# Splitting the causal pooling between GpSimd and VectorE, and a later place for the last swish

### What is the reference?

```python
h = rmsnorm(x, ln_mix)
z = h @ w_in                                  # q | k | v | g | pu | gate logits
ret = retention_chunkwise(rotary(q), rotary(k), v)          # 4 heads, chunks of 128 tokens
y_ret = (silu(g) * groupnorm(ret) * gn_gain) @ w_ret_up
# pooling: 4 groups of 128 channels, windows w = 2, 4, 8, 16
p[group] = windowsum(u, w) / min(t + 1, w) - u              # causal, along the tokens
y_pool = (p @ pool_w * pool_scale) @ w_pool_up
x = x + (sigmoid(gA) * y_ret + sigmoid(gB) * y_pool) @ w_o
x = x + relu(rmsnorm(x) @ w_up) ** 2 @ w_down
out = rmsnorm(x)
```

### What does the change do?

GpSimd makes the window sums alone and signals each with `s_win`; one `scalar_tensor_tensor` on VectorE scales and subtracts (`pooled`), at eight fixed places of VectorE's program (`POOL_AT`). GpSimd's next sums wait for it before they overwrite a buffer, and ScalarE's copies of the pool channels wait for it too. On GpSimd the load of chunk 14 and the sums of group 2 now stand ahead of `group_rstd(s, 5)`, and `group_rstd(s, 6)` behind the sums of group 3. The last swish moves from the `gt` step ahead of the merge to behind the second merge block.

```diff
+WIN_FIRST = (0, 1, 1, 0)
+WIN_LAST = (0, 0, 1, 1)
+POOL_AT = {("pu", 0, 0, 2): (0, 0), ("ga", 1, 0, 0): (0, 1), ("ga", 1, 0, 3): (0, 2), ("ga", 1, 1, 3): (0, 3),
+           ("pu", 0, 1, 2): (1, 0), ("ga", 2, 0, 0): (1, 1), ("ga", 2, 0, 3): (1, 2), ("ga", 2, 1, 3): (1, 3)}
...
+                        if kind == "pu" and 2 * s + half > 0:
+                            act.wait_ge(s_pbf, 8 * s + 4 * half + cb - 3)
...
-                elif kind == "gt" and i == NTB - 2:
-                    swish(s, NTB - 1)
...
+            def pooled(s, half, g):
+                total = ptmp[WIN_LAST[g]]
+                dve.wait_ge(s_win, 8 * s + 4 * half + g + 1)
+                first = 16 if s == 0 and half == 0 else 0
...
+                dve.scalar_tensor_tensor(out=pbf[:, g, half * HT + first:(half + 1) * HT], in0=total[:, 16 + first:528],
+                                         scalar=invcnt[:, g, 15:16], in1=uh[:, g, 16 + first:528], op0=ALU.mult,
+                                         op1=ALU.subtract).then_inc(s_pbf, 1)
...
+                        if (kind, i, half, cb) in POOL_AT:
+                            pooled(s, *POOL_AT[kind, i, half, cb])
...
+                        if half == 0 and cb == 1:
+                            swish(s, NTB - 1)
...
-            def pooling(s, half, g):
+            def window_sums(s, half, g):
+                n = 8 * s + 4 * half + g
                 src = uh[:, g, :]
-                dst_ = pbf[:, g, half * HT:(half + 1) * HT]
                 pool.wait_ge(*free("pu", s, 0, half, g))
+                if n > 0:
+                    pool.wait_ge(s_win, n)
+                if n > 1 and g == 1:
+                    pool.wait_ge(s_pbf, n - 1)
                 for lv in range(g + 1):
...
+                    dst = ptmp[(WIN_FIRST[g] + lv) % 2]
+                    if lv == 1:
+                        pool.wait_ge(s_pbf, n)
...
-                chain(pool.tensor_tensor(out=other[:, 16:528], in0=src[:, 16:528], in1=iw, op=ALU.mult))
-                ins = pool.tensor_tensor(out=dst_, in0=other[:, 16:528], in1=uh[:, g, 16:528], op=ALU.subtract)
...
                 load(s, 12, 13)
                 group_rstd(s, 4)
-                pooling(s, 1, 0)
-                pooling(s, 1, 1)
+                window_sums(s, 1, 0)
+                window_sums(s, 1, 1)
+                window_sums(s, 1, 2)
+                load(s, 14)
                 group_rstd(s, 5)
-                pooling(s, 1, 2)
-                load(s, 14)
+                window_sums(s, 1, 3)
                 group_rstd(s, 6)
-                pooling(s, 1, 3)
                 group_rstd(s, 7)
                 load(s, 15)
```

More of the change, by code:

```diff
@@ L216, in build_program @@
         s_gn, s_agg, s_rstd, s_nmr, s_idn = sem("s_gn"), sem("s_agg"), sem("s_rstd"), sem("s_nmr"), sem("s_idn")
-        s_pl, s_pbf, s_carry = sem("s_pl"), sem("s_pbf"), sem("s_carry")
+        s_pl, s_pbf, s_carry, s_win, s_fx = sem("s_pl"), sem("s_pbf"), sem("s_carry"), sem("s_win"), sem("s_fx")
         s_mix = sem("s_mix")
@@ L313, in load_mix_row @@
                 sp.wait_ge(s_carry, 2 * s)
+                sp.wait_ge(s_pbf, 8 * s)
                 sp.dma_start(out=mix_row, in_=rows_d[:, 3072:4096].rearrange("p (a c) -> p a c", a=2)).then_inc(l_mix, 16)
@@ L852, in step @@
                         swish(s, i - 1)
+            def pooled(s, half, g):
+                total = ptmp[WIN_LAST[g]]
+                dve.wait_ge(s_win, 8 * s + 4 * half + g + 1)
+                first = 16 if s == 0 and half == 0 else 0
+                if first:
+                    dve.tensor_tensor(out=fx, in0=total[:, 16:32], in1=invcnt[:, g, :], op=ALU.mult).then_inc(s_fx, 1)
+                    dve.wait_ge(s_fx, g + 1)
+                    dve.tensor_tensor(out=pbf[:, g, 0:16], in0=fx, in1=uh[:, g, 16:32], op=ALU.subtract)
+                dve.scalar_tensor_tensor(out=pbf[:, g, half * HT + first:(half + 1) * HT], in0=total[:, 16 + first:528],
+                                         scalar=invcnt[:, g, 15:16], in1=uh[:, g, 16 + first:528], op0=ALU.mult,
+                                         op1=ALU.subtract).then_inc(s_pbf, 1)
             def mix(s, half, cb):
@@ L986, in pooling @@
                     lo = 2 * sh - 1
-                    dst = ptmp[lv % 2]
-                    chain(pool.tensor_tensor(out=dst[:, lo:528], in0=src[:, lo:528], in1=src[:, lo - sh:528 - sh], op=ALU.add))
-                    src = dst
-                other = ptmp[(g + 1) % 2]
-                iw = invcnt[:, g, 15:16].broadcast_to([128, 512])
-                chain(pool.tensor_tensor(out=other[:, 16:528], in0=src[:, 16:528], in1=iw, op=ALU.mult))
-                ins = pool.tensor_tensor(out=dst_, in0=other[:, 16:528], in1=uh[:, g, 16:528], op=ALU.subtract)
[L994 to L999, removed]
+                    dst = ptmp[(WIN_FIRST[g] + lv) % 2]
+                    if lv == 1:
+                        pool.wait_ge(s_pbf, n)
+                    ins = pool.tensor_tensor(out=dst[:, lo:528], in0=src[:, lo:528], in1=src[:, lo - sh:528 - sh], op=ALU.add)
+                    if lv == g:
+                        ins.then_inc(s_win, 1)
+                    else:
+                        chain(ins)
+                    src = dst
                 if g == 3:
@@ L1041, in gpsimd_program @@
                 load(s, 11)
-                pooling(s, 0, 0)
+                window_sums(s, 0, 0)
                 group_rstd(s, 2)
-                pooling(s, 0, 1)
-                pooling(s, 0, 2)
+                window_sums(s, 0, 1)
+                window_sums(s, 0, 2)
                 group_rstd(s, 3)
-                pooling(s, 0, 3)
+                window_sums(s, 0, 3)
                 load(s, 12, 13)
                 group_rstd(s, 4)
-                pooling(s, 1, 0)
-                pooling(s, 1, 1)
+                window_sums(s, 1, 0)
+                window_sums(s, 1, 1)
+                window_sums(s, 1, 2)
+                load(s, 14)
                 group_rstd(s, 5)
-                pooling(s, 1, 2)
-                load(s, 14)
+                window_sums(s, 1, 3)
                 group_rstd(s, 6)
-                pooling(s, 1, 3)
                 group_rstd(s, 7)
```

### Where does the old version spend its time?

The page is one execution under the profiler, slowest core; times in us unless marked ns, Lnnn a source line. Parts: engine busy times, 40 slices in busy tenths (PEclk is TensorE's granted clock), DMA queues, the critical chain, the costliest instruction groups (busy, mean ns, idle before and its releaser), DMA issues.

```text
span 1893.4 us, 27080 instructions; the slowest of 8 cores (1890.9 to 1893.4 us)
## 1 busy us (share of the span) xinstructions
PE 1849.1 (98%) x9032; PEld 866.6 (46%) x9032; DVE 835.0 (44%) x1510; ACT 624.2 (33%) x1124; POOL 624.2 (33%) x805
## 2 busy tenths in 40 slices
PE   5999999999999999999999999999999999999998
PEld 2454444444445544444444544444444444444443
DVE  5534561344653455223554445423366344633325
ACT  3265133122426504222233541422222553241122
POOL 2527523122053751222104574222302366321120
PEclk9999999999999999999999999999999999999999
DMA  8974674474866467547676557646668545753442
GB/s 190 163 129 71 164 145 73 84 139 85 190 103 109 90 145 145 86 65 139 108 169 114 84 103 176 114 70 109 122 138 142 95 91 86 156 90 53 81 67 89
DMA packets 128821, 216.28 MB, mean 114 GB/s; under 512 B 97904, under 2 KB 97904, under 8 KB 112176
## 3 DMA queue, kind: packets, MB, share of 16 engines
q0 software_dynamic: 18512, 134.49, 43.2%
q1 hardware_dynamic: 110176, 80.07, 16.7%
HBM read 304.70 MB, written 17.83 MB: 170 GB/s over the span
## 4 chain that ended last, share of the span: by engine, by line
PE 88%; POOL 7%; issue 2%; DVE 1%; DMA 1%; ACT 1%; POOLq 0%; DVEq 0%; SPq 0%; ACTq 0%
PE ps L406 86%; POOL ptmp L988 3%; POOL pbf L993 1%; POOL ptmp L992 1%; POOL stat L967 1%; PE ps L412 1%; DMA cfs<-cf 1%; DMA ring<-wall 1%; DVE stat L818 0%; PE ps L462 0%; ACT ps L630 0%; PE ps L454 0%; PE ps L453 0%; PE ps L441 0%; DVE mem L756 0%
## 5 line engine op out<-in xcount | busy, mean ns | idle before, releaser
L406 PE MATMUL ps<-ring,hT 128*128 128x512 bf16 x2048 | 452.5, 380 | 1.6 <-DMA ring<-wall 1.4
L406 PE MATMUL ps<-sgh,ring 128*128 128x512 bf16 x2048 | 445.3, 379 | 0.0
L406 PE MATMUL ps<-ring,mem 128*128 128x512 bf16 x2048 | 444.0, 379 | 0.0
L782 DVE TENSOR_TENSOR gx<-ps,gx 128x512 f32<-128x512 f32 x320 | 219.4, 689 | 222.9 <-PE ps L406 222.7
L406 PEld LDWEIGHTS ps<-ring,mem 128*128 128x128 bf16 x2048 | 200.3, 98 | 241.7
L406 PEld LDWEIGHTS ps<-sgh,ring 128*128 128x128 bf16 x2048 | 200.0, 98 | 238.7
L406 PEld LDWEIGHTS ps<-ring,hT 128*128 128x128 bf16 x2048 | 199.3, 98 | 235.0 <-issue 4.7
L705 ACT ACTIVATE scr<-ps 128x512 f32<-128x512 f32 x256 | 152.9, 597 | 457.2 <-PE ps L406 457.2
L406 PE MATMUL ps<-hT,ring 128*128 128x512 bf16 x1280 | 296.7, 380 | 4.4 <-ACT uh L683 4.4
L1020 POOL DMA_DIRECT2D ring<-wall x125 | 72.1, 577 | 607.3 <-PE ps L406 588.9
L927 DVE TENSOR_TENSOR mem<-scr 128x512 bf16<-128x512 f32 x128 | 88.6, 692 | 353.1 <-ACT scr L705 353.1
(11 more groups left out here) (89 smaller groups left out, 1381.6 us busy)
## 6 DMA issues: line engine op xcount, KB each, us to landing
ring<-wall POOLq DMA_DIRECT2D x125, 1024.0 KB, 11.2
gx<-x SPq DMA_DIRECT2D x40, 512.0 KB, 7.5
out<-gx SPq DMA_DIRECT2D x31, 512.0 KB, 3.7
vzx<-x SPq DMA_DIRECT2D x24, 512.0 KB, 8.1
ring<-wpf POOLq DMA_DIRECT2D x3, 1024.0 KB, 7.0
cst<-ang SPq DMA_DIRECT2D x4, 512.0 KB, 15.1
rows<-rows SPq DMA_DIRECT2D x3, 512.0 KB, 14.7
uh<-rows SPq DMA_DIRECT2D x3, 512.0 KB, 22.0
```

Source lines behind the costliest of these rows:

```text
L406: ins = pe.matmul(out, lhsT=lhsT, rhs=rhs, start=i == 0, stop=i == len(pairs) - 1)
L782: dve.tensor_tensor(out=x_, in0=bank(*name)[:], in1=x_, op=ALU.add).then_inc(free(*name)[0], 1)
```

### How long did it take before?

| what | value |
|---|---|
| time, median of 3 runs | 1901.35 us (1899.79 to 1902.21) |
| the profiled execution's own time | 1894.96 us |
| its span | 1893.4 us |
| TensorE busy | 1849.1 us (98%) |
| VectorE, ScalarE, GpSimd busy | 835.0, 624.2, 624.2 us |
| TensorE busy in 20 us of the second stage, 652 to 672 us | 17.73 us |
| TensorE busy in 75 us of the first stage, 130 to 205 us | 67.91 us |
| granted clock from 130 to 205, from 205 to 283, from 283 to 565 us | 0.96, 0.97, 1.00 |
| GpSimd, one `group_rstd`, four short instructions (644.35 to 646.28 us) | 1.93 us |

### What was expected?

The prediction took TensorE to bound the kernel, 1849.1 us busy of 1893.4. Its terms, 18 + 2 + 4 - 13 = 11 us more, rounded down to 9, gave 1910 us, 8 times in 10 between 1896 and 1920.

### Faster or slower?

Change in run time: +0.48%.

| what | before | after |
|---|---|---|
| time, median of 4 runs | 1901.09 us (1899.79 to 1902.21) | 1910.29 us (1908.94 to 1914.55) |
| ratio | | 1.0048, 95% interval 1.0036 to 1.006 |
| the profiled execution's own time | 1894.96 us | 1914.55 us, the longest of the four |
| its span, and the spans of the 8 cores | 1893.4 us, 1890.9 to 1893.4 | 1912.9 us, 1903.1 to 1912.9 |
| TensorE busy | 1849.1 us | 1856.5 us |

The change makes the kernel slower by half a per cent. GpSimd gave up 73 us of work and VectorE took on 29, and neither number says what happened to the time. Between the median cores of the two profiled executions it is 15.3 us (1892.1 and 1907.4).

A forecast was written before the change was run, and what follows sets the result against it.

The forecast's parts named there:

- The late swish and the relief of GpSimd remove about 13 us of waits: TensorE's idle time near the pooling: removing most of it saves about 2.5 us a stage, perhaps 5 in the first, 12 to 13 in all.
- VectorE's wait for the last sums holds an o step for 4.5 us in every stage, 18 in all: Second half of each stage: chunk 14's load delays the sums, VectorE's pooled call and the swish; TensorE stands 4.5 us, 18 in all.
- An o step one block earlier may lose 0.5 us, 2 in all: The o step one block before the one held 4.5 us: it may lose 0.5 us, 2 us in all.
- The clock costs 4 us: Granted clock after TensorE's long stalls: about 1 us lost for each stall, 4 us in all.
- Rounded down by 2 us, since VectorE may come through sooner: The summed loss of 11 us was rounded down to 9, since VectorE may come through sooner than added up.

### Why was the prediction nearly right, and where it was not?

The main cause of the slower kernel is an order on GpSimd that VectorE inherits. In the second half of each stage GpSimd now sits out the wait of a weight load (6.20 us in the second stage) before it makes the reciprocal roots and the last window sums; VectorE, in order, stands 9.31 us in the call that needs these sums; and behind that call, after a state update, stands the swish that frees the PSUM banks which the next o step of TensorE (the matmuls of the retention's output) claims. That step stands 5.19 us, and over the four stages TensorE waits 25.9 us for such swishes. With the one load moved behind the sums the kernel took 1885.8 to 1886.5 us instead of 1910.3, with VectorE's call alone moved later 1885.4 to 1886.1. In both the clock, which had fallen after the stalls, came back too, to 0.999 or more on every core.

- *The late swish and the relief of GpSimd remove about 13 us of waits.* Right: the waits at the merge (6.5 us), for the folded weights (4.4) and for the copies of the pool channels (4.4) are gone, 15.3, and one new wait for ScalarE of 1.6 came in the first stage. The late swish alone brought 10.9 of them: by itself it made the kernel 16 us faster.
- *VectorE's wait for the last sums holds an o step for 4.5 us in every stage, 18 in all.* The chain and the sum were right, the parts less so: 2.73, 5.19, 4.90 and 4.90 us, 17.7 together.
- *An o step one block earlier may lose 0.5 us, 2 in all.* This is the term that was mis-sized most: 1.9 us in each stage and once 0.7, 8.2 in all. The same thing happens there on a smaller scale: the loads of chunks 12 and 13 stand ahead of group_rstd 4 and the first sums of the half. With these two loads behind the sums, in the kernel that already had chunk 14 and VectorE's call moved, the stalls were gone (0.7 us left in the first stage) and most cores took 7 us less. The prediction gave its 0.5 us without a working.
- *The clock costs 4 us.* The net came near it, about 3: the median core took 15.3 us longer, and the waits account for 12.2. That is luck, as two errors cancel. Each of the four stalls (2.73 to 5.19 us) is followed by some microseconds at a granted clock of 0.50, that is 1.2 GHz instead of 2.4; TensorE's busy time there, times the missing half, gives 1.3 to 3.0 us for a stall and 6.2 to 9.2 for the four of a core, where the prediction had 4. And the kernel before had lost 4.6 to 6.6 us in such stretches, behind the waits that the change removed (from 160, 201, 669 and 1594 us); the prediction gave nothing back for them. With the load moved no core has such a stretch between 41 and 1840 us: against that kernel the stalls cost 15.8 us of waits and 8 more. After the 5.2 us stall 16 matmuls took 5.05 us, against 3.62 at full clock, and 8 half-size matmuls 0.21 us each, against 0.11. The Trainium skill, page "TensorE: Matmul & The Clock Gate", section "What's actually happening", says that the clock has just these two levels and falls to the lower one when the engine has been idle. What follows the stalls agrees with that (0.50 until 664 us in the second stage, then 1.00); six stretches at 0.81 on two cores, described at the end, do not.
- *Rounded down by 2 us, since VectorE may come through sooner.* It came later in three stages of four (4.90 to 5.19 us, not 4.5), and the median core lost 15 us where the unrounded sum said 11. That the medians of the timed runs differ by only 9.2, so near the predicted 9, is luck: it lies in the 1901 us of the kernel before, which took 1895 in its profiled execution and in three runs beside the experiments. Why its timed runs took 1901 the record does not show.

What the split itself brought: with the load and VectorE's call both moved GpSimd is busy 553 us instead of the 623 of the kernel with the late swish alone, and the kernel takes 1881.1 to 1882.3 us against 1879.2 to 1879.6. With the loads of chunks 12 and 13 moved too, most cores came to 1869.3 to 1873.7 us, against 1872.8 to 1878.1 with the late swish alone: about 4 us, the size of the wait for the copies of the pool channels (4.4 us) that the split removed. So of GpSimd's 70 us the kernel had waited for some 4.

### What carries over to other kernels?

Moving half of a job from one in-order engine to another makes the second wait wherever the first waits, for reasons that have nothing to do with the job. Before such a hand-off, list what stands ahead of the producer in its program (here loads that wait for TensorE) and what stands behind the consumer in its own (here a swish that frees PSUM), and put the consumer where nothing urgent stands behind it. Measure the parts of a change apart: here one part was worth 16 us and the other cost more than that.

### What did the runs show of the hardware?

Where a pooled call of VectorE and a pass of GpSimd start together, one of them takes longer. In the changed kernel, second stage, the timeline:

```profile
636.08 0.75 DVE L869 SCALAR_TENSOR_TENSOR pbf<-ptmp,cfs,uh 128x512 bf16<-128x512 f32 x1 [4.90 <-POOL ptmp L1017]
636.17 1.58 POOL L1017 TENSOR_TENSOR ptmp<-uh 128x527 f32<-128x527 f32 x1 [0.20 <-POOL ptmp L1017]
...
639.13 1.64 DVE L869 SCALAR_TENSOR_TENSOR pbf<-ptmp,cfs,uh 128x512 bf16<-128x512 f32 x1 [1.64 <-POOL ptmp L1017]
639.16 1.06 POOL L1017 TENSOR_TENSOR ptmp<-uh 128x527 f32<-128x527 f32 x1
```

At 636 VectorE keeps its 0.75 us and GpSimd's pass takes 1.58 instead of 1.06; at 639 GpSimd keeps its 1.06 and VectorE's call takes 1.64, ending 0.55 us after GpSimd. The start in the record does not say who came first. The Trainium skill, page "SBUF — State Buffer", section "Who interferes with whom", says that a VectorE instruction with two SBUF inputs contends with a GpSimd instruction that reads SBUF, through a port pair that is an exclusive lock. The two durations fit one waiting for most of the other (0.89 and 0.52 us longer). With the loads of chunks 12, 13 and 14 and VectorE's last call all moved later, both long instructions are as long, 1.64 and 1.58 us, and the o step behind them does not stall; there the call of 1.64 us ran beside the issues of two loads on GpSimd instead of a pass.

How much a stall costs beyond its length was the other surprise: about 8 us of lower clock for four stalls of 2.7 to 5.2 us in a kernel that is at 0.999 without them.

The granted clock also fell without any stall. In the profiled execution of the changed kernel cores 2 and 3 had six stretches of 5 to 6 us at a granted clock of 0.81, from 68, 505, 688, 975, 1061 and 1445 us, with TensorE busy throughout; together they cost 5.6 us, which is what sets core 3, the slowest (1912.9 us), apart from the median core (1907.4). What lowered the clock there no run shows.
